# Shift and scale vectors of a trunk layer: weight blocks as the stationary operand of an unsplit fp32 product

## The chip, the core and the metric

The kernel runs on one core of a Trainium2 chip. The metric is the device time of one execution in microseconds (us). TensorE multiplies, VectorE (DVE) and ScalarE (ACT) do elementwise work, GpSimd (POOL) some of it too, and SyncE (SP) issues most of the loads from memory.

## The reference, cut to what matters

One trunk layer over two groups of tokens: 128 context tokens under the condition `c_ctx`, and 512 latent tokens under `c`. Six vectors of 1024 channels come from each condition, and the first two of them shift and scale the first normalised input:

```
mod = silu(cond) @ ada_w + ada_b          # (2, 1024) @ (1024, 6 * 1024)
sh1, sc1, gt1, sh2, sc2, gt2 = split(mod, 6)
h = rms_norm(x, norm_g[0]) * (1 + sc1) + sh1
y = mixers(h @ w_in) @ w_out
x = x + gt1 * rms_norm(y, norm_g[1])
h = rms_norm(x, norm_g[2]) * (1 + sc2) + sh2
y = (silu(gate) * val) @ ffn_down         # val, gate from a conv over h @ ffn_up
x = x + gt2 * rms_norm(y, norm_g[3])
```

All is float32. `sh1` and `sc1` are 2 x 2048 numbers, and need 8 MB of `ada_w`.

## The kernel before, in words

Tokens stand in 5 tiles of 128. To keep float32 accuracy at the speed of a rounded type (fp32r), a weight block is **split**: ScalarE copies it from RAW to WHI (rounded), VectorE subtracts and leaves the rest in WLO, and TensorE multiplies by both parts. Loads, splits and products go through one ring of 4 slots (`RING`), in units of 512 KB (a slot of 128 x 1024). SyncE loads a unit when its slot of RAW is free: for a split unit when both halves of the split before are done (`wait_raw`), for an unsplit one (`raw_unit`, the units of kind "ada") when TensorE has read it.

Every engine walks the same list of steps, `PLAN`, which opens with `HEAD_STEPS` (line 60) and goes on with `MIX_STEPS`; what an engine does at a step is in its own `mix`, and it works strictly in this order. Before each step ScalarE and VectorE first split all units up to a goal computed ahead (`split_to(goal[...])`, lines 458 to 476), so a split stands in their queue ahead of the step's own work.

The steps of the opening:

- `pos`: TensorE spreads the rows of the position table (4 fp32 products with an 8-row stationary operand, line 1538).
- `xs` g: ScalarE squares and sums token tile g, VectorE scales it into XN. `xt` g: TensorE transposes it (8 transposes of 128 x 128, line 1557), ScalarE copies it to Y (line 784).
- `consts`: TensorE transposes small tables (lines 1546 to 1551), VectorE copies them out (lines 1121 to 1124).
- `ad` i, i from 0 to 3: the 512 columns i of shift and scale, from 4 units (each two of the eight 128-row chunks of the contraction). The two conditions are the stationary operand here (CONDHL, high and low parts, zeros up to 128 columns), and the halves of the weights move through, 512 columns at a time: 32 products (line 1465), which sum up in PSUM to rows of 4 x 512.
- `rows` i: VectorE copies these rows to MODROW (line 1033), TensorE turns them to columns with 4 products of 2 columns each (line 1475), and VectorE adds the bias into MODC (line 1019). After `rows` 3, AMOD is made (line 1010) and `mod1` is signalled.

Then ScalarE and VectorE shift and scale Y chunk by chunk (lines 751 and 1306) and split it to Hhi and Hlo (lines 894 and 1334), and `first_tiles` (line 1499) multiplies the chunks by the units `q` 0 and `q` 1 as they come. From there on TensorE is nearly always busy with the mixers, the output projection and the feed-forward part. The later steps `ad` 4 to 11 and `ada` are of the same kind and are not touched.

Of the kernel before, what the change touches and what calls it, by code (L numbers as in the profile page):

```python
# [26 lines left out]
BF16 = mybir.dt.bfloat16  # L27
ALU = mybir.AluOpType
ACT = mybir.ActivationFunctionType

P = 128
D = 1024
KC = D // P
# [11 lines left out]
RING = 4  # L45
# [11 lines left out]

HEAD_STEPS = [("pos", 0), ("xs", 0), ("ad", 0), ("xs", 1), ("consts", 0), ("ad", 1), ("xt", 0), ("rows", 0), ("xs", 2),  # L60
              ("xt", 1), ("xs", 3), ("ad", 2), ("rows", 1), ("xt", 2), ("xs", 4), ("xt", 3), ("rows", 2), ("xt", 4),
              ("ad", 3), ("rows", 3)]
MIX_STEPS = [
# [78 lines left out]
def plan_pairs(loops):  # L142
# [12 lines left out]

    turn = 0
    for s in PLAN:
        if s[0] in ("B", "C", "xs", "pos"):
            continue
        if s[0] in ("consts", "xt"):  # L160
            use(s, 3 if s[0] == "consts" else 2 + s[1] % 2, 1)
            continue
        use(s, turn % 2, readers.get(s[0], 1))
        turn += 1
# [15 lines left out]
def hybrid_trunk_layer(nc, x_prompt, x_sample, state_C, state_n, state_m, c, c_ctx, norm_g, ada_w, ada_b, w_in,  # L180
# [22 lines left out]
    with ExitStack() as ctx:  # L203
# [30 lines left out]
        ONES = sb("ONES", [P, P])  # L234
        MODC = sb("MODC", [P, 6 * KC, 2])
        BCOL = sb("BCOL", [P, 6 * KC])
        SCOL = sb("SCOL", [P, 44])
        FW = sb("FW", [P, 3, 2 * FT])
        AMOD = sb("AMOD", [P, 2, 2, KC])
# [162 lines left out]
            return SLOT if UNITS[n][0] == "vg" else D  # L402

        def raw_unit(n):
            return UNITS[n][0] == "ada"

        def is_split(n):

# [49 lines left out]
        for at_, (stage, s) in enumerate(ALL):  # L458
# [11 lines left out]
                    break  # L470
                n += 1
            goal[at_] = n
        goal[0] = 2
        first = UPTO[("ad", 3)]
        for at_, n in ((PLAN.index(("ad", 3)), first + 1), (PLAN.index(("rows", 3)), first + 2)):
            goal[at_] = n
        UP_STEP = len(PLAN) + len(PLAN_OUT)
        goal[UP_STEP - 1] = UP0 + AHEAD

# [240 lines left out]
        def _(act):  # L720
# [161 lines left out]
            for at_, s in enumerate(PLAN):  # L882
                if at_ == len(HEAD_STEPS):

                    act.wait_ge(mod1, 1)
                    for g in range(TILES - 2, TILES):
                        wait_copied(act, ("xt", g))
                    modulate(0)
                    for k in range(KC):
                        if k % 2:  # L890
                            act.wait_ge(h_dve, k // 2 + 1)
                        else:
                            act.wait_ge(h_act, k // 2 + 1)
                        act.activation(Hhi[:, k, :], Y[:, k, :], ACT.Copy).then_inc(h_hi, 1)
                        if k % 2 == 0 and k + 2 < KC:
                            modulate(k + 2)
                split_to(goal[at_])
                if s == ("o", 1):
                    chunks_to(3)
                mix(s)  # L900
# [74 lines left out]
        def _(dve):  # L975
# [38 lines left out]

            def shift_scale(s):

                t = wait_filled(dve, s)
                b, n = AD_BLOCKS[s[1]][0], len(AD_BLOCKS[s[1]])
                dve.tensor_tensor(MODC[:, b:b + n, :], t[:, 0:2 * n].rearrange("p (m g) -> p m g", g=2),
                                  BCOL[:, b:b + n].unsqueeze(2).to_broadcast([P, n, 2]), ALU.add)\  # L1020
                    .then_inc(drained[USE[s][0]], 1)
                if b + n in (2 * KC, 5 * KC):
                    wait_copied(dve, s)
                    modulation(int(b > 2 * KC))
# [72 lines left out]
            def mix(s):  # L1097
                kind, n = s
                if kind == "ada":
                    ada(s, n)  # L1100
                elif kind == "ad":
                    take_rows(s, P * len(AD_BLOCKS[n]), ("rows", n))
                elif kind == "rows":
                    shift_scale(s)
# [218 lines left out]
            for at_, s in enumerate(PLAN):  # L1323
                if at_ == len(HEAD_STEPS):

                    dve.wait_ge(mod1, 1)
                    for g in range(TILES - 2, TILES):
                        wait_copied(dve, ("xt", g))
                    modulate(1)
                    for k in range(KC):  # L1330
                        if k % 2 == 0 and k + 3 < KC:
                            modulate(k + 3)
                        dve.wait_ge(h_hi, k + 1)
                        dve.tensor_tensor(Hlo[:, k, :], Y[:, k, :], Hhi[:, k, :].bitcast(F32), ALU.subtract)\
                            .then_inc(h_lo, 1)
                split_to(goal[at_])
                if s == ("o", 1):
                    chunks_to(3)
# [103 lines left out]
        def _(pe):  # L1442
            def ada(key, first):

                t = wait_free(pe, key)
                for q in range(4):
# [4 lines left out]
                                         start=(q == 0 and k == 0), stop=(q == 3 and k == 1))  # L1451
                    last.then_inc(ada_used if q < 3 else filled[USE[key][0]], 1)

            def split_rows(s):

                t = wait_free(pe, s)
# [30 lines left out]
            def first_tiles():  # L1487

                steps = [("q", i) for i in range(2)]
                tiles = [wait_free(pe, s) for s in steps]  # L1490
                for s in steps:
                    wait_split(pe, UPTO[s] - 1)
                for k in range(KC):
                    pe.wait_ge(h_lo, k + 1)
                    for s, t in zip(steps, tiles):
                        slot = (UPTO[s] - 1) % RING
                        for n, (w, h) in enumerate(((WHI, Hhi), (WHI, Hlo), (WLO, Hhi))):
                            for half in range(2):
# [25 lines left out]
            def mix(s):  # L1524
                kind, n = s
                if kind == "ada":
                    ada(s, UPTO[s] - 4)
                elif kind == "ad":
                    split_rows(s)
                elif kind == "p2":  # L1530
                    piece2(s, ("ada", n))
                elif kind == "rows":
                    columns(s)
                elif kind == "pos":
                    pe.wait_ge(pool_made, 10)
# [286 lines left out]
```

## Time and profile before

| | |
|---|---|
| median of 3 runs | 903.47 us (903.39 to 909.05) |
| the profiled execution's own time | 897.62 us |
| its span in the profile | 895.9 us |
| TensorE (PE) busy | 851.8 us, 95% of the span |
| VectorE busy | 531.6 us, 59% |
| ScalarE busy | 357.0 us, 40% |
| TensorE busy in the first of 40 slices (0 to 22.4 us), in tenths | 5 |

The span runs from the first instruction to the last. PE is TensorE multiplying, PEld TensorE loading a stationary operand, which overlaps. An fp32 product that is not a transpose shows as two instructions of each (L1475: 32 products, 64 instructions); below, each of the two is called a pass. The duration of one matmul holds its latency: in a stream, the distance from start to start tells what it costs. The column PEclk is the clock granted to TensorE, 1.00 for 2.4 GHz and 0.50 for 1.2 GHz; the records of it begin at 27.9 us, so that a 1.00 before that is no measurement, and the distances of the products tell the level there.

### The profile page before, as it was taken

What the parts mean: (1) busy time and instruction counts of PE and PEld (TensorE: products, weight loads), DVE (VectorE), ACT (ScalarE), POOL (GpSimd) and SP (SyncE); (2) the same over time, 40 slices, a digit from 0 to 9 for tenths busy, and PEclk for the clock granted to TensorE, in tenths of its full rate; (3) what the DMA queues carried; (4) which work ended last, traced back from release to release, by engine and by line L of the source; (5) the groups of instructions that cost most, each with busy time, mean ns of one, the idle gap of its engine ahead of it and who ended that gap; (6) DMA issues with size and microseconds to landing.
All of it is one profiled execution on the core that took longest, in us unless ns stands there. A gap on an engine that the chain in (4) does not pass through costs nothing.

```text
span 895.9 us, 13277 instructions
## 1 busy us (share of the span) xinstructions
PE 851.8 (95%) x5019; PEld 747.2 (83%) x5019; DVE 531.6 (59%) x763; ACT 357.0 (40%) x566; POOL 70.2 (8%) x94
## 2 busy tenths in 40 slices
PE   5779989999999999989999999999999999999996
PEld 2569978889886678767999999999999967888785
DVE  3963285677566574778655555555555555434854
ACT  5673342321221143666434343443424443334642
POOL 4820000000000002630000000000000000000000
PEclk9979998999999899999999999999999999999999
DMA  8663113373323158336322312223132144332662
GB/s 287 219 176 104 54 44 107 94 85 111 95 71 117 45 192 275 136 94 190 93 73 69 94 57 84 70 70 94 49 91 70 47 150 155 118 130 106 196 200 98
DMA packets 97919, 103.22 MB, mean 115 GB/s; under 512 B 6383, under 2 KB 79247, under 8 KB 97751
## 3 DMA queue, kind: packets, MB, share of 16 engines
q1 hardware_dynamic: 93959, 94.74, 34.8%
q0 software_dynamic: 2064, 6.23, 2.4%
q10 hardware_dynamic: 1856, 1.71, 0.8%
q8 instruction: 26, 0.43, 0.2%
q14 instruction: 14, 0.11, 0.0%
HBM read 99.91 MB, written 2.75 MB: 115 GB/s over the span
## 4 chain that ended last, share of the span: by engine, by line
PE 86%; DVE 7%; ACT 3%; issue 3%; DMA 1%; DVEq 0%; ACTq 0%; SPq 0%
PE PAIR L1510 46%; PE PAIR L1707 21%; PE PAIR L1450 3%; DVE WLO L995 2%; PE PAIR L1499 2%; PE PAIR L1465 2%; PE PAIR L1520 2%; PE PAIR L1669 2%; PE PAIR L1664 2%; PE PAIR L1647 1%; PE PAIR L1630 1%; PE PAIR L1678 1%; ACT WHI L747 1%; PE PAIR L1636 1%; PE PAIR L1538 1%
## 5 line engine op out<-in xcount | busy, mean ns | idle before, releaser
L1510 PE MATMUL PAIR<-Hhi,WHI 128*128 128x320 f32 x928 | 216.4, 311 | 4.8 <-DVE SA L1156 3.8
L1510 PE MATMUL PAIR<-Hhi,WLO 128*128 128x320 f32 x928 | 214.7, 310 | 0.0
L1510 PE MATMUL PAIR<-Hlo,WHI 128*128 128x320 f32 x928 | 214.5, 310 | 0.0
L995 DVE TENSOR_TENSOR WLO<-RAW,WHI 128x1024 fp32r<-128x1024 f32 (+1 forms) x115 | 144.1, 1265 | 54.4 <-ACT WHI L747 53.6
L1510 PEld LDWEIGHTS PAIR<-Hhi,WHI 128*128 128x128 f32 x928 | 156.2, 189 | 7.0 <-DVE SA L1156 4.0
L1510 PEld LDWEIGHTS PAIR<-Hlo,WHI 128*128 128x128 f32 x928 | 156.6, 188 | 0.0
L1510 PEld LDWEIGHTS PAIR<-Hhi,WLO 128*128 128x128 f32 x928 | 156.3, 188 | 0.0
L747 ACT ACTIVATE WHI<-RAW 128x1024 fp32r<-128x1024 f32 (+1 forms) x115 | 118.8, 1048 | 28.5 <-DMA RAW<-in_ada_w_dram 8.2
L1707 PE MATMUL PAIR<-WHI,ASHI 128*128 128x512 f32 x300 | 94.9, 397 | 4.9 <-DVE ASLO L1319 4.0
L1707 PE MATMUL PAIR<-WHI,ASLO 128*128 128x512 f32 x300 | 94.9, 398 | 0.0
L1707 PE MATMUL PAIR<-WLO,ASHI 128*128 128x512 f32 x300 | 94.6, 397 | 0.0
L954 ACT ACTIVATE UP<-PAIR 128x128 f32<-128x128 f32 x132 | 36.5, 350 | 139.6 <-PE PAIR L1510 139.6
L1416 DVE SCALAR_TENSOR_TENSOR CV<-UP,FW,CV 128x642 f32<-128x642 f32 x88 | 78.2, 888 | 12.9 <-DVE CV L1412 1.7
L1412 DVE TENSOR_SCALAR CV<-UP,FW 128x642 f32<-128x642 f32 x44 | 24.5, 556 | 88.1 <-ACT UP L954 86.9
L1707 PEld LDWEIGHTS PAIR<-WHI,ASHI 128*128 128x128 f32 x300 | 56.2, 189 | 20.3 <-issue 5.5
L1707 PEld LDWEIGHTS PAIR<-WLO,ASHI 128*128 128x128 f32 x300 | 57.0, 190 | 13.7
L1707 PEld LDWEIGHTS PAIR<-WHI,ASLO 128*128 128x128 f32 x300 | 56.7, 189 | 13.3
L1404 DVE TENSOR_TENSOR WLO<-RAW,WHI 128x1024 fp32r<-128x1024 f32 x44 | 53.8, 1222 | 14.8 <-ACT WHI L948 14.4
L879 ACT ACTIVATE ASHI<-ACTF 128x386 fp32r<-128x386 f32 (+1 forms) x44 | 20.4, 470 | 78.9 <-PE PAIR L1707 78.9
L1319 DVE TENSOR_TENSOR ASLO<-ACTF,ASHI 128x386 fp32r<-128x386 f32 (+1 forms) x44 | 21.4, 492 | 43.8 <-ACT ASHI L879 43.8
L948 ACT ACTIVATE WHI<-RAW 128x1024 fp32r<-128x1024 f32 x44 | 46.8, 1063 | 0.1
L1465 PE MATMUL PAIR<-WHI,CONDHL 128*128 128x256 f32 (+1 forms) x96 | 33.9, 376 | 10.0 <-DVE WLO L995 9.8
(222 smaller groups left out, 929.4 us busy)
## 6 DMA issues: line engine op xcount, KB each, us to landing
RAW<-in_ada_w_dram SPq DMA_DIRECT2D x48, 512.0 KB, 4.1
RAW<-in_ffn_up_dram SPq DMA_DIRECT2D x44, 512.0 KB, 3.7
RAW<-in_ffn_down_dram SPq DMA_DIRECT2D x44, 512.0 KB, 3.4
RAW<-in_w_in_dram SPq DMA_DIRECT2D x20, 512.0 KB, 4.5
RAW<-in_w_out_dram SPq DMA_DIRECT2D x16, 512.0 KB, 4.7
out_dram<-X SPq DMA_DIRECT2D x5, 512.0 KB, 5.7
X<-in_x_sample_dram POOLq DMA_DIRECT2D x4, 512.0 KB, 8.0
XSA<-in_x_sample_dram ACTq DMA_DIRECT2D x2, 512.0 KB, 6.2
```

The costliest lines, as they stand in the source:

```text
L747: act.activation(WHI[:, u % RING, 0:width(u)], RAW[:, u % RING, 0:width(u)], ACT.Copy)\
L948: act.activation(WHI[:, u % RING, 0:D], RAW[:, u % RING, 0:D], ACT.Copy).then_inc(hi_split, 1)
L954: last = act.activation(UP[:, q, r, o:o + b - a], PAIR[pair][:, a:b], ACT.Copy)
L995: dve.tensor_tensor(WLO[:, u % RING, 0:w], RAW[:, u % RING, 0:w], WHI[:, u % RING, 0:w].bitcast(F32), ALU.subtract).then_inc(lo_split, 1)
L1319: dve.tensor_tensor(ASLO[:, m % 3, 0:w], src, ASHI[:, m % 3, 0:w].bitcast(F32), ALU.subtract)\
L1404: dve.tensor_tensor(WLO[:, u % RING, 0:D], RAW[:, u % RING, 0:D], WHI[:, u % RING, 0:D].bitcast(F32), ALU.subtract).then_inc(lo_split, 1)
L1412: dve.tensor_scalar(CV[:, q, r, :], UP[:, q, r, 0:AW], FW[:, 0, bass.ds(f, 1)], None, ALU.mult)\
L1416: dve.scalar_tensor_tensor(out=CV[:, q, r, :], in0=UP[:, q, r, k:k + AW], scalar=FW[:, k, bass.ds(f, 1)], in1=CV[:, q, r, :], op0=ALU.mult ...
L1450: last = pe.matmul(t[0:4, 0:512], COND[:, 2 * q + k, :], RAW[:, u % RING, 512 * k:512 * k + 512], start=(q == 0 and k == 0), stop=(q == 3 ...
L1465: last = pe.matmul(t[:, 0:w], CONDHL[:, c:c + P], part[:, u % RING, w * k:w * k + w], start=(q == 0 and k == 0 and part is WHI), stop=(q = ...
L1510: last = pe.matmul(t[:, 512 * half:512 * half + HALF], w[:, n_or_slot, cols(k)], h[:, k, HALF * half:HALF * half + HALF], start=(k == 0 an ...
L1707: last = pe.matmul(t[:, c0:c0 + 512], a[:, m % 3, o:o + P], w[:, u % RING, c0:c0 + 512], start=(k == 0 and n == 0), stop=(k == last_k and ...
```

## The change

The units of `ad` 0 to 3 are no longer split. The weights become the stationary operand: each 128 x 128 block of RAW is loaded into TensorE, and the two condition columns move through it (N = 2), as a plain fp32 product that starts and stops in columns of its own in PSUM (`direct_columns`). That makes 8 products per unit, 32 per step, 128 in all. The result is a column already, in 8 parts, so VectorE sums the parts (`tensor_reduce`) and adds the bias; the copy to MODROW and TensorE's step `rows` are gone. RAW's slots are now freed by TensorE. The splits of the units `q` 0 and `q` 1 are moved behind `mod1`. The list of steps is reordered.

```diff
-HEAD_STEPS = [("pos", 0), ("xs", 0), ("ad", 0), ("xs", 1), ("consts", 0), ("ad", 1), ("xt", 0), ("rows", 0), ("xs", 2),
-              ("xt", 1), ("xs", 3), ("ad", 2), ("rows", 1), ("xt", 2), ("xs", 4), ("xt", 3), ("rows", 2), ("xt", 4),
+RAW_AD = 4
+HEAD_STEPS = [("pos", 0), ("xs", 0), ("ad", 0), ("xs", 1), ("consts", 0), ("xt", 0), ("rows", 0), ("xs", 2), ("ad", 1),
+              ("xt", 1), ("rows", 1), ("xs", 3), ("xt", 2), ("ad", 2), ("rows", 2), ("xs", 4), ("xt", 3), ("xt", 4),
               ("ad", 3), ("rows", 3)]
...
         def raw_unit(n):
-            return UNITS[n][0] == "ada"
+            return UNITS[n][0] == "ada" or UNITS[n][0] == "ad" and UNITS[n][1] < RAW_AD
...
-        goal[0] = 2
-        first = UPTO[("ad", 3)]
-        for at_, n in ((PLAN.index(("ad", 3)), first + 1), (PLAN.index(("rows", 3)), first + 2)):
-            goal[at_] = n
+        first = UPTO[("ad", RAW_AD - 1)]
+        for at_ in range(len(HEAD_STEPS)):
+            goal[at_] = first
...
# ScalarE, behind the opening
+                    split_to(first + 1)
                     act.wait_ge(mod1, 1)
...
                         act.activation(Hhi[:, k, :], Y[:, k, :], ACT.Copy).then_inc(h_hi, 1)
+                        split_to(first + 2)
...
# VectorE, shift_scale (step rows)
+                raw = s[1] < RAW_AD
+                if raw:
+                    s = ("ad", s[1])
                 t = wait_filled(dve, s)
                 b, n = AD_BLOCKS[s[1]][0], len(AD_BLOCKS[s[1]])
+                if raw:
+                    link(dve.tensor_reduce(MSUM[:, :, :], t[:, 0:2 * n * KC].rearrange("p (k m g) -> p m g k", k=KC, m=n),
+                                           AX.X, ALU.add))
+                    t = MSUM[:, :, :].rearrange("p m g -> p (m g)")
                 dve.tensor_tensor(MODC[:, b:b + n, :], t[:, 0:2 * n].rearrange("p (m g) -> p m g", g=2),
...
# VectorE, behind the opening
                     dve.wait_ge(mod1, 1)
                     for g in range(TILES - 2, TILES):
                         wait_copied(dve, ("xt", g))
+                    split_to(first + 1)
                     modulate(1)
...
                         dve.tensor_tensor(Hlo[:, k, :], Y[:, k, :], Hhi[:, k, :].bitcast(F32), ALU.subtract)\
                             .then_inc(h_lo, 1)
+                        split_to(first + 2)
...
# TensorE
+            def direct_columns(s):
+
+                t = wait_free(pe, s)
+                n = len(AD_BLOCKS[s[1]])
+                per = KC // n
+                for q in range(n):
+                    u = UPTO[s] - n + q
+                    pe.wait_ge(raw_in[u % RING], raw_count(u))
+                    for k in range(per):
+                        for m in range(n):
+                            o = P * (n * k + m)
+                            c = 2 * (n * (per * q + k) + m)
+                            last = pe.matmul(t[:, c:c + 2], RAW[:, u % RING, o:o + P], COND[:, per * q + k, 0:4:2],
+                                             start=True, stop=True)
+                    last.then_inc(ada_used if q < n - 1 else filled[USE[s][0]], 1)
...
                 steps = [("q", i) for i in range(2)]
                 tiles = [wait_free(pe, s) for s in steps]
-                for s in steps:
-                    wait_split(pe, UPTO[s] - 1)
                 for k in range(KC):
                     pe.wait_ge(h_lo, k + 1)
                     for s, t in zip(steps, tiles):
+                        if k == 0:
+                            wait_split(pe, UPTO[s] - 1)
...
-                elif kind == "ad":
+                elif kind == "ad" and n < RAW_AD:
+                    direct_columns(s)
+                elif kind == "ad":
                     split_rows(s)
...
-                elif kind == "rows":
+                elif kind == "rows" and n >= RAW_AD:
                     columns(s)
```

What is left out of it passes over the steps `rows` 0 to 3 when PSUM pairs are dealt out, and gives MSUM its place.

The order of TensorE's instructions around the second step `ad`, before:

```order
L1465 MATMUL PAIR<-WHI,CONDHL 128x512
L1465 MATMUL PAIR<-WLO,CONDHL 128x512
L1557 MATMUL PAIR<-IDENT,XN 128x128 x8
L1475 MATMUL PAIR<-SELHL,MODROW 128x2 x4
L1557 MATMUL PAIR<-IDENT,XN 128x128 x8
L1465 MATMUL PAIR<-WHI,CONDHL 128x512
L1465 MATMUL PAIR<-WLO,CONDHL 128x512
```

and TensorE's whole opening with the change, up to the first product of `first_tiles`:

```order
L1569 MATMUL PAIR<-POS_112,SELR 128x512 x4
L1479 MATMUL PAIR<-COND,RAW 128x2 x32
L1577 MATMUL PAIR<-IDENT,SMALL 128x44
L1578 MATMUL PAIR<-IDENT,BROWS 128x48
L1580 MATMUL PAIR<-IDENT,FROWS 128x44 x3
L1582 MATMUL PAIR<-IDENT,WS 128x128 x4
L1588 MATMUL PAIR<-IDENT,XN 128x128 x8
L1479 MATMUL PAIR<-COND,RAW 128x2 x32
L1588 MATMUL PAIR<-IDENT,XN 128x128 x16
L1479 MATMUL PAIR<-COND,RAW 128x2 x32
L1588 MATMUL PAIR<-IDENT,XN 128x128 x16
L1479 MATMUL PAIR<-COND,RAW 128x2 x32
```

The 128 products of 512 moving columns are gone, and so are the 16 of line 1475; 128 products of 2 moving columns stand in four runs of 32, and the transposes of the token tiles stand between the runs.

The order of VectorE's instructions at the end of the opening, before:

```order
L995 TENSOR_TENSOR WLO<-RAW,WHI 128x1024 x2
L1033 COPY MODROW<-PAIR 4x512
L995 TENSOR_TENSOR WLO<-RAW,WHI 128x1024
L1019 TENSOR_TENSOR MODC<-PAIR,BCOL 128x8
L1010 SCALAR_TENSOR_TENSOR AMOD<-MODC,SCOL 128x8 x2
L1306 TENSOR_SCALAR Y<-Y,AMOD,MODC 128x128
L1306 TENSOR_SCALAR Y<-Y,AMOD,MODC 128x512
L1306 TENSOR_SCALAR Y<-Y,AMOD,MODC 128x128
L1306 TENSOR_SCALAR Y<-Y,AMOD,MODC 128x512
L1334 TENSOR_TENSOR Hlo<-Y,Hhi 128x640 x2
```

and with the change:

```order
L1027 TENSOR_REDUCE MSUM<-PAIR 128x8
L1030 TENSOR_TENSOR MODC<-MSUM,BCOL 128x8
L1014 SCALAR_TENSOR_TENSOR AMOD<-MODC,SCOL 128x8 x2
L999 TENSOR_TENSOR WLO<-RAW,WHI 128x1024
L1317 TENSOR_SCALAR Y<-Y,AMOD,MODC 128x128
L1317 TENSOR_SCALAR Y<-Y,AMOD,MODC 128x512
L1317 TENSOR_SCALAR Y<-Y,AMOD,MODC 128x128
L1317 TENSOR_SCALAR Y<-Y,AMOD,MODC 128x512
L1346 TENSOR_TENSOR Hlo<-Y,Hhi 128x640
L999 TENSOR_TENSOR WLO<-RAW,WHI 128x1024
L1346 TENSOR_TENSOR Hlo<-Y,Hhi 128x640
```

The copy to MODROW is gone, and the two splits of `q` have moved from ahead of AMOD to behind it: one ahead of the first scaling of Y, one between the first and the second Hlo.

## Rows read from the trace of the kernel before

**Rows 1.** The page: the chain that ended last, share of the span by engine.
```profile
PE 86%; DVE 7%; ACT 3%; issue 3%; DMA 1%; DVEq 0%; ACTq 0%; SPq 0%
```

**Rows 2.** The same chain in order of time, 0 to 75: start, us, what.
```profile
5.88 7.20 PE PAIR L1538 x8
...
22.64 2.28 DVE WLO L995
...
41.41 1.22 DVE WLO L995
...
53.40 1.24 DVE WLO L995
...
61.17 13.90 PE PAIR L1499 x80
```

**Rows 3.** Timeline, TensorE's opening: start, us, engine, line, out<-in, shapes, count.
```profile
13.00 0.29 PEld L1465 LDWEIGHTS PAIR<-WHI,CONDHL 128*128 128x128 f32 x1 [1.50 <-issue]
...
14.02 0.63 PE L1465 MATMUL PAIR<-WHI,CONDHL 128*128 128x512 f32 x1
...
24.77 0.18 PEld L1546 LDWEIGHTS PAIR<-IDENT,SMALL 44*128 44x128 f32 x1 [0.65 <-issue]
...
25.46 1.11 PE L1551 MATMUL PAIR<-IDENT,WS 128*128 128x128 f32 x4
26.16 0.34 PEld L1465 LDWEIGHTS PAIR<-WHI,CONDHL 128*128 128x128 f32 x1
...
33.28 0.40 PE L1465 MATMUL PAIR<-WLO,CONDHL 128*128 128x512 f32 x1
...
33.98 1.04 PE L1557 MATMUL PAIR<-IDENT,XN 128*128 128x128 f32 x8
...
43.80 1.05 PE L1475 MATMUL PAIR<-SELHL,MODROW 4*128 4x2 f32 x8
44.78 3.54 PE L1557 MATMUL PAIR<-IDENT,XN 128*128 128x128 f32 x16
48.25 1.10 PE L1475 MATMUL PAIR<-SELHL,MODROW 4*128 4x2 f32 x8
```

**Rows 4.** Groups of TensorE by shape: count, busy us, mean ns of one.
```profile
L1475 PE MATMUL PAIR<-SELHL,MODROW 4*128 4x2 f32 x64 | 9.1, 251 | 1.2 <-DVE MODROW L1033 1.2
```

**Rows 5.** Windows: length, busy us of PE, PEld, DVE, ACT, POOL; PEclk, DMA share, GB/s.
```profile
41.50:44.90 3.40, 2.23 (x13) 1.76 (x14) 3.40 (x4) 2.01 (x3) 2.92 (x6) 1.00 0.29 63
44.50:45.00 0.50, 0.50 (x6) 0.48 (x6) 0.50 (x2) 0.00 (x0) 0.50 (x1) 0.97 0.81 254
45.00:48.30 3.30, 3.30 (x17) 2.97 (x15) 1.69 (x3) 1.65 (x2) 3.30 (x8) 0.50 1.03 301
48.00:48.50 0.50, 0.50 (x4) 0.26 (x2) 0.00 (x0) 0.50 (x1) 0.50 (x2) 0.62 1.16 345
58.70:65.40 6.70, 4.23 (x16) 4.26 (x17) 5.26 (x11) 6.67 (x12) 0.00 (x0) 0.50 0.54 152
```

**Rows 6.** Timeline, VectorE and TensorE around the end of the opening.
```profile
49.33 0.87 DVE L1116 TENSOR_SCALAR XN<-XSA,STAT 128x1024 f32<-128x1024 f32 x1
...
56.51 1.20 DVE L995 TENSOR_TENSOR WLO<-RAW,WHI 128x1024 fp32r<-128x1024 f32 x1
...
57.72 0.17 DVE L1019 TENSOR_TENSOR MODC<-PAIR,BCOL 128x8 f32<-128x8 f32 x1
57.92 0.24 DVE L1010 SCALAR_TENSOR_TENSOR AMOD<-MODC,SCOL 128x8 f32<-128x8 f32 x2
...
58.20 1.51 DVE L1306 TENSOR_SCALAR Y<-Y,AMOD,MODC 128x128 f32<-128x128 f32 x4
...
60.20 0.83 DVE L1334 TENSOR_TENSOR Hlo<-Y,Hhi 128x640 fp32r<-128x640 f32 x1 [0.48 <-ACT Hhi L894]
```

**Rows 7.** DMA issues of 0 to 62: count, KB each, median us to landing.
```profile
RAW<-in_ada_w_dram SPq DMA_DIRECT2D x16, 512.0 KB, 4.9
...
XSB<-in_x_sample_dram SPq DMA_DIRECT2D x2, 512.0 KB, 10.3
```

More of the change, by code:

```diff
@@ L29 @@
 ACT = mybir.ActivationFunctionType
+AX = mybir.AxisListType
 P = 128
@@ L157, in plan_pairs @@
     for s in PLAN:
-        if s[0] in ("B", "C", "xs", "pos"):
+        if s[0] in ("B", "C", "xs", "pos") or s[0] == "rows" and s[1] < RAW_AD:
             continue
@@ L236, in hybrid_trunk_layer @@
         BCOL = sb("BCOL", [P, 6 * KC])
+        MSUM = sb("MSUM", [P, 4, 2])
         SCOL = sb("SCOL", [P, 44])
@@ L1100, in mix @@
                     ada(s, n)
-                elif kind == "ad":
+                elif kind == "ad" and n >= RAW_AD:
                     take_rows(s, P * len(AD_BLOCKS[n]), ("rows", n))
```

## The prediction

> **What bounds the kernel now.** First the page's account of the chain that ended last [rows 1]: 86% of the span is TensorE, so what delays TensorE delays the end. Read in order of time [rows 2], the chain shows that the opening is the exception: it runs through TensorE's position products from 5.88 to 13.08, and after that mostly through VectorE's splits (WLO at 22.64, at 41.41 and at 53.40, and the ScalarE copies ahead of them) until `first_tiles` starts at 61.17; from there it stays on TensorE. So the change is worth what it does to one moment: AMOD ready, at 58.16 (57.92 + 0.24) [rows 6], and TensorE's start 3 us later. In what follows I ask when that moment comes if each product runs as its nearest row says.
>
> **The level of the clock in the opening.** The same fp32r product lasts 0.63 us at 14.02 and 0.40 us at 33.28 [rows 3]: TensorE begins at the lower level (1.2 GHz). The position products, back to back for 7.2 us with 8 rows in use [rows 2], did not lift it, for the 0.63 follows them. Four transposes took 1.11 us at 25.46, eight of the same shape 1.04 us at 33.98 [rows 3], so the rise lies between. Later the clock fell just before 45.0 (0.97 in the half microsecond before, 0.50 after) [rows 5]; before that fall TensorE was busy 2.23 of 3.40 us, the last 1.05 us of it with the eight passes of line 1475 that move two columns [rows 3, 5]. It rose again in the window 48.00 to 48.50, whose mean of 0.62 puts it at 48.38 [rows 5], after 3.5 us of nothing but transposes [rows 3].
>
> **What is removed.** 16 ScalarE copies and 16 VectorE subtractions ahead of the products, and 128 products of 512 columns. On the chain this was the waiting for splits. VectorE's copy to MODROW and TensorE's four small products go too, at each step. All of that no longer stands between a landed unit and its product, so TensorE can go through the opening without a pause; the time then is the sum of TensorE's own work.
>
> **What is added: 256 passes.** 128 fp32 products, each of two passes, and each pass loads a new stationary operand of 128 columns to move two columns. The nearest row is line 1475, also fp32 with 128 stationary and 2 moving columns: 64 instructions for 32 products [rows 4], eight passes in 1.05 us with a latency of 0.25, which is (1.05 - 0.25) / 7 = 0.114 us a pass at the upper level [rows 3, 4]. Its stationary operand has 4 rows, the new one has 128; I take the load to cost the same. At the lower level there are two bounds. The transposes go from (1.04 - 0.25) / 7 = 0.113 to (48.25 - 44.78) / 16 = 0.217 us apiece [rows 3], a factor of 1.9, which makes 0.217 of a pass too; full scaling is a factor of 2, or 0.228. The one row that touches it is line 1475 at 48.25: 1.10 instead of 1.05 us, when the clock rose at 48.38, that is after 0.13 us [rows 3, 5]; full scaling would have cost 0.065 more, it cost 0.05, so some 0.75 of it, and a pass of 0.20. Between 0.20 and 0.228 I take **0.21 us**. The floor is no dependence at all, 0.114.
>
> Which level? I take the **lower** one for all four blocks. The position products leave it low, and the new stream begins behind them; the eight passes of two columns at 43.80 stand right before a fall [rows 3, 5], while full products and transposes stand before both rises. Against it: line 1475 and the position products used 4 and 8 rows, the new blocks use 128, and no row of this trace has a long run of weight loads at full rows.
>
> Between the blocks stand transposes, and the trace says that transposes alone can lift the clock (45.00 to 48.38) [rows 5]. Two runs of 16 stand before the third and fourth block. A lift that lasted through the following block would save 64 x (0.21 - 0.114) = 6.1 us; I count none, since the two-column passes at 43.80 ended in a fall, and keep up to 12.3 us for the lower end. The Trainium skill, "TensorE: Matmul & The Clock Gate", Part 4, says that the upper clock does not engage in transpose mode; by that rule no lift could come, and the sum would stand at its value without one. The row at 48.38 shows a lift after transposes alone, so the trace disagrees with the page, and the measurement decides.
>
> **The sum, at the lower level.** TensorE's first product after the position products stands at 13.00 [rows 3].
> - 256 passes x 0.21: 53.8.
> - The transposes of `consts`: 26.16 - 24.77 = 1.4 [rows 3].
> - 40 transposes of tokens x 0.217: 8.7.
> - The latency of the last pass: 0.25 [rows 4].
> - VectorE: the reduction of 64 numbers a partition, which the trace does not have, between the 0.17 of line 1019 (8 numbers) and the 0.83 of line 1334 (640) [rows 6], nearer the first: 0.25; the addition 0.17; AMOD 0.24; hand-overs 0.1: together 0.76.
>
> AMOD is ready at 13.0 + 53.8 + 1.4 + 8.7 + 0.25 + 0.76 = 77.9 instead of 58.16: 19.7 later.
> - Behind it, the first split of `q` now stands ahead of VectorE's scaling: 1.20 us [rows 6], of which VectorE had 0.48 idle before its first Hlo [rows 6]: 0.7 later. The second split stands behind the first Hlo, while TensorE works on the first chunk of `q` 0, and costs nothing; were it late, `q` 1 would wait, by no more than its 1.20.
>
> Total **+20.4 us**. Nothing in the rest of the kernel gives it back, since the chain is TensorE's own from 61.17 on [rows 1, 2].
>
> What I cost at nothing. The loads: a unit now keeps its slot until TensorE has read it, 16 passes or 3.4 us; four slots make 13.4 us against 4.9 from issue to landing [rows 7]. The token tiles: squares and scaling have lost the splits from their queues and come earlier; only the last XN stands on VectorE behind the step `rows` 2, for 0.25 + 0.17 + 0.87 and a reciprocal, some 1.5 us, which the eight transposes of tile 3 (8 x 0.217 = 1.7 us) cover; at the upper level they would take 0.9 and leave 0.6 uncovered. The rise for `first_tiles` from the lower level: before, the clock was at 0.50 there as well [rows 5].
>
> On the profiled execution's own 897.6 us this gives 918.0; that execution was 5.85 us below the median of the runs. The forecast is against the median: 903.5 + 20.4 = 923.9, so **924 us**.
>
> **The rivals.**
>
> *The stream of loads lifts the clock (not slower).* Place: the four blocks on TensorE. If 128 rows of weights loaded without pause count as work, the clock rises within the first block and stays. Then 13.0 + 64 x 0.21 + 192 x 0.114 + half the 1.4 + 40 x 0.113 + 0.25 + 0.76 + 0.6 = 55.1 and, with the 0.7 behind AMOD, -2.4: 901 us; if it rose early in the first block, up to 6 less, 895. It decides from a mean pass of 0.13 us downward (0.21 - 20.4 / 256), which only the upper level gives. For it: TensorE would never be idle. Against it: the rows on the level above. Chance 0.16.
>
> *The pass costs the same at both levels (not slower).* Lower level, but 0.114: 256 x 0.096 = 24.6 less, -4.2, 899 us. Against it: the 0.05 of the row at 48.25. Chance 0.05. The Trainium skill, "TensorE: Matmul & The Clock Gate", section on LDWEIGHTS, gives 128 columns / 1.2, which is 107 ns, for a load whatever the clock; by that figure the estimate would be 256 x 0.107 = 27.4 us, and the time 897.5. The trace's 0.114 at the upper level is close to it, the slower row at 48.25 speaks against it.
>
> *The constants come late (slower still).* SyncE issues the constants behind the loads of units 4 and 5, which now wait until TensorE has read units 0 and 1, at 13.0 + 32 x 0.21 = 19.7; the last of them is issued some 2 us later and lands 4.9 to 10.3 us after that [rows 7], at 26.6 to 32.0, where TensorE wants them at 26.4. I took 0.2 for nothing, since the queues are emptier than when the 10.3 was seen. At worst +5.6: 929 us. A load of a full 128-row operand that costs more than the 4-row one would show here too. Chance 0.05.
>
> That the change does not do what it says can be left out: the instruction order shows the 128 products and no split in the opening.
>
> **How the numbers follow.** The forecast, lower level throughout or nearly, has 0.72; its own range is 908 to 930 (a pass of 0.20 or 0.228 is -2.6 or +4.6, lifts by the transposes up to -12.3). The two cases that end at 895 to 903 have 0.21, the late constants 0.05, and 0.02 is left for a gain that I do not see. For the range I reach down to 900, which takes in the middle of the first rival, and up to 930. A difference of 1%, 9.0 us, is about what a measurement of this kernel can tell. Slower by more than that: 0.66 of the forecast (0.06 lie under 912.5) and the late constants, 0.71. Within it: 0.06 and most of the two rivals, 0.25. Faster: 0.04.
>
> **What would show it.** In the changed kernel's profile: eight passes of the two-column product in 1.7 us (0.21) or in 0.9 (0.114); PEclk at 0.50 from 30 to 75 us, perhaps with a piece of 1.00 behind a run of transposes; TensorE's stationary loads without a pause from 13 us on; AMOD near 78, and the first product of `first_tiles` near 82 instead of 61.17. AMOD before 58 would make the prediction wrong and its step on the clock, or that on the pass, the one that failed; a pause of TensorE before `consts` would point to the third rival.

## The result, and the profile after

| | before | after |
|---|---|---|
| median | 903.43 us (4 runs, 902.98 to 909.05) | 918.16 us (4 runs, 916.42 to 924.54) |
| the profiled execution's own time | 897.62 us | 924.54 us |
| its span | 895.9 us | 922.8 us |

The change made the kernel slower: the ratio is 1.015, with a 95% interval of 1.010 to 1.021. That is +14.7 us on the medians, where +20.4 was forecast; 918.16 lies in the range of 900 to 930. The following rows are of the changed kernel's profiled execution, each group against its counterpart before the prediction.

The page, shares of the chain that ended last, against [rows 1]:

```profile
PE 89%; DVE 6%; ACT 2%; issue 2%; DMA 1%; DVEq 0%; ACTq 0%; SPq 0%
```

The same chain in order of time (start, us, what), against [rows 2]:

```profile
5.68 7.19 PE PAIR L1569 x8
12.87 13.74 PE PAIR L1479 x64
...
77.46 0.24 DVE MSUM L1027
...
78.20 1.23 DVE WLO L999
...
81.85 16.35 PE PAIR L1528 x96
```

TensorE's share went up by three points and those of VectorE and ScalarE went down: the splits are gone from the opening's chain. From 5.68 to 77.4 it now holds TensorE alone, product after product without a gap, and TensorE's own work is longer than the waits that it replaced.

The timeline of TensorE (start, us, line, out<-in, shapes, count), against [rows 3]:

```profile
12.80 13.81 PE L1479 MATMUL PAIR<-COND,RAW 128*128 128x2 f32 x64
26.55 0.33 PE L1577 MATMUL PAIR<-IDENT,SMALL 44*128 44x44 f32 x1
...
29.86 13.65 PE L1479 MATMUL PAIR<-COND,RAW 128*128 128x2 f32 x64
43.36 3.65 PE L1588 MATMUL PAIR<-IDENT,XN 128*128 128x128 f32 x16
46.81 13.65 PE L1479 MATMUL PAIR<-COND,RAW 128*128 128x2 f32 x64
...
63.77 13.65 PE L1479 MATMUL PAIR<-COND,RAW 128*128 128x2 f32 x64
81.85 0.87 PE L1528 MATMUL PAIR<-Hhi,WHI 128*128 128x320 f32 x2 [4.42 <-DVE Hlo L1346]
```

The blocks take the same time (a quarter each of the 54.8 us below), so the level is the same from the first to the last. A pass costs (13.65 - 0.25) / 63 = 0.213 us; the transposes between the blocks cost (46.81 - 43.36) / 16 = 0.216, which is the price of the lower level in [rows 3]. No row in brackets stands before `consts` at 26.55: the constants were there.

The groups of the new line (count, busy us, mean ns of one), against [rows 4]:

```profile
L1479 PE MATMUL PAIR<-COND,RAW 128*128 128x2 f32 x256 | 54.8, 351 | 0.0
L1479 PEld LDWEIGHTS PAIR<-COND,RAW 128*128 128x128 f32 x256 | 55.1, 333 | 1.5 <-issue 1.5
```

256 passes, 54.8 us: the whole price of the change stands in these two rows, and idle time is none. [Rows 5] has no counterpart, since this execution's clock records begin at 86.36, with a rise inside `first_tiles`; ahead of that the distances of the products tell the level.

VectorE at the end of the opening, against [rows 6]:

```profile
77.46 0.23 DVE L1027 TENSOR_REDUCE MSUM<-PAIR 128x8 f32<-128x64 f32 x1 [15.67 <-PE PAIR L1479]
77.72 0.17 DVE L1030 TENSOR_TENSOR MODC<-MSUM,BCOL 128x8 f32<-128x8 f32 x1
77.92 0.24 DVE L1014 SCALAR_TENSOR_TENSOR AMOD<-MODC,SCOL 128x8 f32<-128x8 f32 x2
78.20 1.23 DVE L999 TENSOR_TENSOR WLO<-RAW,WHI 128x1024 fp32r<-128x1024 f32 x1
```

AMOD is ready at 77.92 + 0.24 = 78.16 instead of 58.16. VectorE had nothing to do for 15.67 us before the last reduction: the engine that bounded the opening now waits for TensorE.

The DMA issues of 0 to 82, against [rows 7]:

```profile
RAW<-in_ada_w_dram SPq DMA_DIRECT2D x16, 512.0 KB, 3.8
```

A unit lands in 3.8 us instead of 4.9. TensorE needs 3.4 us for one (13.65 / 4), so a slot that it has read has three units, 10.2 us, until it is wanted again, and no row of the four blocks has a wait in brackets: the loads bound nothing.

### The profile page after: what moved, and what is told of

It reads as the page before. It is cut to its first block, busy times and chain, and to the rows that moved or that the text cites. A ratio compares the mean times of both kernels' runs of the same rounds, so it can differ in the third digit from the quotient of the medians.

```text
span 922.8 us, 13511 instructions
## 1 busy us (share of the span) xinstructions
PE 890.1 (96%) x5179; PEld 792.3 (86%) x5179; DVE 508.2 (55%) x747; ACT 341.2 (37%) x550; POOL 63.8 (7%) x94
## 4 chain that ended last, share of the span: by engine, by line
PE 89%; DVE 6%; ACT 2%; issue 2%; DMA 1%; DVEq 0%; ACTq 0%; SPq 0%
PE PAIR L1539 45%; PE PAIR L1738 20%; PE PAIR L1479 6%; PE PAIR L1463 2%; PE PAIR L1528 2%; PE PAIR L1549 2%; PE PAIR L1700 2%; PE PAIR L1695 2%; DVE WLO L999 1%; PE PAIR L1494 1%; PE PAIR L1678 1%; PE PAIR L1661 1%; PE PAIR L1588 1%; PE PAIR L1667 1%; PE PAIR L1709 1%
## 5 line engine op out<-in xcount | busy, mean ns | idle before, releaser
L999 DVE TENSOR_TENSOR WLO<-RAW,WHI 128x1024 fp32r<-128x1024 f32 (+1 forms) x99 | 122.4, 1242 | 43.0 <-ACT WHI L749 42.4
L749 ACT ACTIVATE WHI<-RAW 128x1024 fp32r<-128x1024 f32 (+1 forms) x99 | 102.6, 1048 | 23.0 <-DMA RAW<-in_w_in_dram 12.2
L1425 DVE TENSOR_SCALAR CV<-UP,FW 128x642 f32<-128x642 f32 x44 | 24.4, 556 | 86.5 <-ACT UP L958 85.3
L1738 PEld LDWEIGHTS PAIR<-WHI,ASLO 128*128 128x128 f32 x300 | 57.1, 190 | 13.6
L1417 DVE TENSOR_TENSOR WLO<-RAW,WHI 128x1024 fp32r<-128x1024 f32 x44 | 53.8, 1223 | 14.7 <-ACT WHI L952 14.4
L1479 PEld LDWEIGHTS PAIR<-COND,RAW 128*128 128x128 f32 x256 | 55.1, 333 | 1.5 <-issue 1.5
L1479 PE MATMUL PAIR<-COND,RAW 128*128 128x2 f32 x256 | 54.8, 351 | 0.0
L881 ACT ACTIVATE ASHI<-ACTF 128x386 fp32r<-128x386 f32 (+1 forms) x44 | 20.4, 470 | 81.4 <-PE PAIR L1738 81.4
```

Of the source, the lines that this page charges most:

```text
L749: act.activation(WHI[:, u % RING, 0:width(u)], RAW[:, u % RING, 0:width(u)], ACT.Copy)\
L881: act.activation(ASHI[:, m % 3, 0:w], src, ACT.Copy).then_inc(act_hi, 1)
L999: dve.tensor_tensor(WLO[:, u % RING, 0:w], RAW[:, u % RING, 0:w], WHI[:, u % RING, 0:w].bitcast(F32), ALU.subtract).then_inc(lo_split, 1)
L1417: dve.tensor_tensor(WLO[:, u % RING, 0:D], RAW[:, u % RING, 0:D], WHI[:, u % RING, 0:D].bitcast(F32), ALU.subtract).then_inc(lo_split, 1)
L1425: dve.tensor_scalar(CV[:, q, r, :], UP[:, q, r, 0:AW], FW[:, 0, bass.ds(f, 1)], None, ALU.mult)\
L1479: last = pe.matmul(t[:, c:c + 2], RAW[:, u % RING, o:o + P], COND[:, per * q + k, 0:4:2], start=True, stop=True)
```

## The experiments

Times with an interval have a run of the kernel before on the same chip beside them. "Unaltered" is the changed kernel itself.

### Is it the operand that moves, or that the splits went?

**moving_rows**: the weights stay unsplit fp32, but move, 512 columns at a time, and the conditions are the stationary operand. The step `rows` (MODROW, line 1475 before) is back, and a few steps of the list stand in another order for it (not shown).

```diff
-                        for m in range(n):
-                            last = pe.matmul(t[:, c:c + 2], RAW[:, u % RING, o:o + P], COND[:, per * q + k, 0:4:2],
-                                             start=True, stop=True)
+                        last = pe.matmul(t[0:4, 0:512], COND[:, per * q + k, :], RAW[:, u % RING, 512 * k:512 * k + 512],
+                                         start=(q == 0 and k == 0), stop=(q == n - 1 and k == per - 1))
```

> The same unsplit fp32 weights, but as the moving operand: 8 products of 512 columns per block with the conditions as the stationary operand, then rows to columns as before the change. Each block has 16 passes of 512 columns; the position products took 0.85 us for such a pass at the lower clock, so 13.7 us a block, the same as 64 passes of 0.213. Theory (the two-column passes leave the clock low): here the clock rises in the first block, the later ones take some 7 us, AMOD near 55 us, 20 to 25 us below the changed kernel and 0 to 5 below the kernel before. Rival (the clock has nothing to do with what moves; fp32 products cost what they cost): 13.7 us for each block, AMOD near 80 us, as slow as the changed kernel.

Measured: 907.53 us, ratio 1.004 (1.002 to 1.006). TensorE's timeline in moving_rows:

```profile
12.89 9.33 PE L1476 MATMUL PAIR<-RAW,COND 128*4 128x512 f32 x16
25.93 0.30 PE L1574 MATMUL PAIR<-IDENT,SMALL 44*128 44x44 f32 x1 [3.71 <-DMA WS<-in_gmlp_ws_dram]
...
31.13 8.74 PE L1476 MATMUL PAIR<-RAW,COND 128*4 128x512 f32 x16
...
42.84 7.03 PE L1476 MATMUL PAIR<-RAW,COND 128*4 128x512 f32 x16
...
52.82 7.03 PE L1476 MATMUL PAIR<-RAW,COND 128*4 128x512 f32 x16
```

The same weights take 7.03 us a block at the upper level, against 13.65: the first two blocks are longer since the clock rises within them. AMOD came at 62.15, not near 55, and the kernel is 0.4% slower than the one before instead of faster, for a reason that the bracket names: with a shorter first block TensorE waited 3.71 us for the constants, and the clock had fallen by the time that it went on (the second block's 8.74). That is the mechanism of the prediction's third rival, in another kernel.

What the two operands cost at one level can be told too. From start to start, a pass of 512 columns takes 0.853 us at the lower level and 0.429 at the upper (both in the first block of moving_early, below), so a block of 16 is 13.65 or 6.9 us; 64 passes of two columns are 64 x 0.213 = 13.6 or 64 x 0.112 = 7.2 us (0.112: warm_burst, below). At the same level they cost about the same: what separates 13.65 from 7.03 is the level that each stream leaves.

**moving_early**: moving_rows, with the seven constants' loads in one piece right behind the first four units.

```diff
-                    for dst, src in consts[4 * (n - RING):4 * (n - RING) + 4]:
+                    for dst, src in consts:
```

> moving_rows with the seven loads of constants issued right after the first four units instead of behind units 4 and 5. In moving_rows TensorE waited 3.71 us for the last of them (WS) before consts, the clock fell, and the second block began at the lower level. Theory (that wait and the fall behind it are what is missing): no wait before consts, no fall, second to fourth block some 7 us each, AMOD near 54 us against 62.2 in moving_rows and 58.2 in the kernel before; ratio to before 0.993 to 0.998. Rival (the ring of loads cannot feed a unit every 1.7 us, or the token tiles are late): the blocks have waits in them and AMOD stays at 58 to 62, ratio 1.00 or more.

Measured: 900.11 us, ratio 0.995 (0.993 to 0.998). TensorE's timeline, the row of AMOD and two windows of moving_early (stretch, length, busy us of PE, PEld, DVE, ACT, POOL, PEclk, DMA share, GB/s):

```profile
12.68 8.95 PE L1475 MATMUL PAIR<-RAW,COND 128*4 128x512 f32 x16
21.56 0.25 PE L1573 MATMUL PAIR<-IDENT,SMALL 44*128 44x44 f32 x1
...
24.43 7.03 PE L1475 MATMUL PAIR<-RAW,COND 128*4 128x512 f32 x16
...
57.41 0.87 PE L1524 MATMUL PAIR<-Hhi,WHI 128*128 128x320 f32 x2 [4.16 <-DVE Hlo L1345]
```
```profile
53.49 0.24 DVE L1013 SCALAR_TENSOR_TENSOR AMOD<-MODC,SCOL 128x8 f32<-128x8 f32 x2
```
```profile
16.60:54.00 37.40, 35.88 (x141) 13.75 (x139) 11.40 (x25) 12.48 (x21) 24.05 (x39) 1.00 0.75 234
54.20:57.40 3.20, 0.00 (x0) 0.02 (x1) 3.20 (x7) 3.17 (x6) 0.00 (x0) 0.50 0.86 219
```

No wait at 21.56, AMOD at 53.73, the first product at 57.41: 3.8 us ahead of the kernel before, and 4.3 us in the times (the ratio's 0.48% of 905). The clock is at the upper level from block 1 until TensorE has nothing to do. So unsplit weights are worth something once the constants' loads stand ahead of units 4 and 5; without that (moving_rows) they were not, and no run moves these loads in the kernel before. It is the other choice of the stationary operand, with the level that it leaves, that costs 81.85 - 57.41 = 24.4 us: the changed kernel did not wait for its constants.

**moving3_split1**: moving_early with the last of the four blocks split as before (`RAW_AD = 3`, and the splits' goals set for it).

```diff
-RAW_AD = 4
+RAW_AD = 3
```

> moving_early with the last block split as before the change (32 fp32r products of 512 columns, 3.7 us at the upper clock instead of 6.9), its four splits behind the third token transposes on ScalarE and VectorE. If the last block is bound by TensorE, AMOD comes 2 to 3 us earlier than in moving_early. If it is bound by its units' landing and their splits one after the other, 0 to 1 us, or later.

Measured: 898.82 us, ratio 0.994 (0.991 to 0.996). TensorE's timeline in moving3_split1:

```profile
46.65 0.47 PE L1493 MATMUL PAIR<-WHI,CONDHL 128*128 128x512 f32 x1 [1.41 <-DVE WLO L1001]
...
49.37 0.50 PE L1493 MATMUL PAIR<-WHI,CONDHL 128*128 128x512 f32 x1 [0.48 <-DVE WLO L1001]
...
57.68 0.87 PE L1527 MATMUL PAIR<-Hhi,WHI 128*128 128x320 f32 x2 [4.16 <-DVE Hlo L1348]
```

Waits for the splits are back, AMOD stands at 54.00 against 53.73, and the first product at 57.68 against 57.41: the second case of the expectation, no better than moving_early in the opening. The two versions cannot be told apart by their intervals; both are below the kernel before by less than 1%, and below the changed one.

### Does the stream of two-column passes hold the clock?

**warm_burst**: five fp32 products of 512 columns with full rows ahead of block 1, whose results nobody reads.

```diff
+                    for _ in range(5 if u == 0 else 0):
+                        pe.matmul(t[:, 512:1024], IDENT[:, :], RAW[:, 0, 0:512], start=True, stop=True)
```

> The changed kernel with 5 fp32 products of 512 columns at full rows put ahead of the first block (their result is not read): 10 passes, 8.5 us at the lower clock, less when it rises within. Theory (two-column passes do not hold the clock): it is at the upper level when the block begins, passes of about 0.112 us for a few us, then it falls within the first or second block and passes are 0.213 again; AMOD at 78 to 84 us. Rival (they hold it, and only the position products with their 8 rows left it low): 0.112 in all four blocks, AMOD near 57 us.

Measured: 915.94 us (one execution). TensorE's timeline in warm_burst, then windows of it, with the columns as above:

```profile
12.71 6.12 PE L1476 MATMUL PAIR<-RAW,IDENT 128*128 128x512 f32 x10
18.67 9.95 PE L1481 MATMUL PAIR<-COND,RAW 128*128 128x2 f32 x64
...
46.03 10.54 PE L1481 MATMUL PAIR<-COND,RAW 128*128 128x2 f32 x64
```
```profile
16.00:22.60 6.60, 6.60 (x43) 5.07 (x42) 3.31 (x4) 2.83 (x5) 6.60 (x6) 1.00 0.29 87
22.80:32.80 10.00, 9.72 (x49) 9.58 (x48) 1.51 (x6) 0.38 (x1) 8.81 (x21) 0.50 0.76 241
...
46.70:49.90 3.20, 3.20 (x30) 3.20 (x31) 0.92 (x2) 2.50 (x5) 0.00 (x0) 1.00 0.21 36
50.20:60.20 10.00, 10.00 (x49) 10.00 (x49) 1.22 (x4) 1.10 (x2) 0.00 (x0) 0.50 0.61 193
```

The products of 512 columns lifted the clock, and it fell at 22.7 inside block 1, with TensorE and its loads busy all the time: the stream did not hold it, and in the four blocks of the changed kernel it did not lift it. What the expectation did not have: the clock rose again behind each run of transposes, and each time fell within the block that followed, which took 10.54 us instead of 13.65. AMOD came at 71.16 for that, 6.8 us ahead of the earliest that was expected.

**half_products**: only the even chunks of the contraction.

```diff
-                    for k in range(per):
+                    for k in range(0, per, 2):
```

> The changed kernel with every second product left out (only the even ones of the eight 128-row chunks of the contraction are multiplied, so shift and scale are wrong): 128 passes instead of 256. Theory (passes set the opening one for one): AMOD 27 us earlier than 78.2, less 2 to 3 us because the constants, whose loads stand behind units 4 and 5 on SyncE, then come late: 51 to 54 us. Rival (something else is next to bind soon, the ring of loads or the token tiles): AMOD at 60 or later.

Measured: 892.5 us (one execution). Its timeline, TensorE and then ScalarE:

```profile
13.15 6.99 PE L1479 MATMUL PAIR<-COND,RAW 128*128 128x2 f32 x32
...
26.36 3.85 PE L1479 MATMUL PAIR<-COND,RAW 128*128 128x2 f32 x32
...
51.38 0.87 PE L1528 MATMUL PAIR<-Hhi,WHI 128*128 128x320 f32 x2 [6.78 <-DVE Hlo L1346]
```
```profile
46.55 1.06 ACT L749 ACTIVATE WHI<-RAW 128x1024 fp32r<-128x1024 f32 x1 [4.87 <-DMA RAW<-in_w_in_dram]
```

Half the passes make block 1 half as long (6.99), at the price forecast for the lower level; in the later blocks rises behind the transposes took off more, and AMOD stood at 45.30, 5.7 us ahead of the earliest that was expected. The number of passes and the level set the opening. The last row is the next bound: AMOD was there, and the first product had to wait for `q` 0, which landed at 46.5.

### Do the transposes' rises explain +14.7 instead of +20.4?

**after_again**, **after_look** and **after_look2** are unaltered, to see more executions.

> The changed kernel unaltered, for a second trace and a narrower interval. Theory (TensorE's 256 passes at the lower clock set the opening): a pass of 0.21 us again, AMOD near 78 us unless the clock is lifted in the opening; every block of 64 passes at the upper clock takes 6 us off. Ratio to before 1.015 to 1.023, which is +14 to +21 us. Rival (the profiled execution was unusual, and the timed ones, 6 us shorter, ran the opening as before): ratio 1.00 to 1.01.

> The changed kernel unaltered, one more trace. Two traces of it showed the opening at the lower clock throughout and 920 to 924.5 us, while its timed runs lay mostly at 912 to 918. Theory (in those the token transposes lift the clock, as they did three times in warm_burst and in half_products): with a lift, 30 passes at 0.112 in the block behind it, 3 us less each, AMOD at 69 to 75; without one AMOD near 78 again. Rival (the 6 us lie behind the opening): AMOD near 78 in a run of 912 to 918 us too.

> The changed kernel unaltered, one more trace, to catch an execution of 912 to 918 us. Theory (lifts in the opening make the difference): AMOD near 78 and some 920 to 925 us without a lift, or 3 us less for each lift. Rival (the difference lies behind the opening): AMOD near 78 at 912 to 918 us.

Measured: after_again 916.89 us, ratio 1.015 (1.010 to 1.019); the other two 921.93 and 924.82 (one execution each). All three traces show the lower level through the whole opening and the first product at 81.91, 81.91 and 81.83: nothing of a rise in them, while most of the untraced executions took 912 to 918. None of the traced ones lay there, so these traces decide nothing between the theory and the rival.

**after_shift**: one product of 512 columns ahead of block 1, to move everything behind it.

```diff
+                    for _ in range(1 if u == 0 else 0):
+                        pe.matmul(t[:, 512:1024], IDENT[:, :], RAW[:, 0, 0:512], start=True, stop=True)
```

> The changed kernel with one fp32 product of 512 columns ahead of the first block (two passes, 1.7 us at the lower clock; its result is not read), so that all later runs of transposes stand 1.7 us later. Theory (whether a run of 16 transposes, 3.5 us, lifts the clock depends on when it falls): one or two lifts here, each making about 30 passes of the block behind it 0.112 us long and saving 3 us: AMOD at 73.5 to 77 instead of 78.2 + 1.7 = 79.9. Rival (transposes lift the clock only where full products ran before them, as in warm_burst): no lift, AMOD at 79.9.

Measured: 926.54 us (one execution); the first product of `first_tiles` at 83.53, 1.7 later, and no rise. The shift brought none, as this run's rival said; but the rival's reason falls with after_pair below, which has a rise with no full-row product of 512 columns ahead of it.

**short_runs** and **after_pair** (unaltered), on the same chip: short_runs puts half of each of the blocks 2, 3 and 4 ahead of the transposes of tiles 0, 2 and 4, so that the long runs of transposes are cut.

```diff
-                    direct_columns(s)
+                    direct_columns(s, range(0 if n == 0 else 2, 4))
...
                 elif kind == "xt":
+                    if n in (0, 2, 4):
+                        direct_columns(("ad", n // 2 + 1), range(2))
```

> The same products and transposes as the changed kernel, in another order on TensorE: half of each of the blocks 2, 3 and 4 (two units, 32 passes) stands ahead of the transposes of tiles 0, 2 and 4, so that no more than eight token transposes stand in a row, 1.7 us at the lower level, instead of 16 (3.65 us) or of the constants' and eight. Theory (in the executions that lie at 912 to 918 the clock rises behind the long runs of transposes, each time for some 3.4 us, which no trace of the changed kernel has caught): without long runs no rise comes, and the median goes up by 3 to 9 us against the unaltered change of the same call, to 919 to 926, with a mean granted clock of 0.975 to 0.985, since nothing is recorded ahead of the first product of first_tiles. Rival (the rises have nothing to do with the runs of transposes, or the 6 us lie behind the opening): the median and the mean clocks are those of the unaltered change within 2 us. In the trace, both: blocks at 0.213 a pass, AMOD near 78.

> The changed kernel, unaltered, on the same chip as short_runs, for the comparison: a median of 915 to 919 and mean granted clocks mostly of 0.957 to 0.966, as in its earlier executions; its profile at the lower level through the whole opening, with the first product of first_tiles at 81.9.

Measured: short_runs 921.71 us (920.09 to 926.71), ratio 1.021 (1.017 to 1.024); after_pair 919.26 us (915.82 to 921.82), ratio 1.017 (1.013 to 1.021). The mean granted clocks of short_runs are 0.976 to 0.983 in all six executions, as expected; of after_pair three are 0.963 to 0.966 (915.82 to 918.51 us) and three 0.981 to 0.983 (920.01 to 921.82). And this time the trace of the unaltered kernel holds a rise, against what was expected of it. Its timeline of TensorE, and windows:

```profile
43.49 3.28 PE L1588 MATMUL PAIR<-IDENT,XN 128*128 128x128 f32 x16
46.61 10.87 PE L1479 MATMUL PAIR<-COND,RAW 128*128 128x2 f32 x64
...
78.85 0.88 PE L1528 MATMUL PAIR<-Hhi,WHI 128*128 128x320 f32 x2 [4.42 <-DVE Hlo L1346]
```
```profile
46.30:49.60 3.30, 3.30 (x32) 3.30 (x31) 0.92 (x2) 3.27 (x6) 0.00 (x0) 1.00 0.17 52
49.80:57.30 7.50, 7.50 (x36) 7.50 (x37) 0.00 (x0) 0.31 (x2) 0.00 (x0) 0.50 0.66 205
```

The upper level from the end of the transposes on, the lower one from 49.7, the third block 2.8 us shorter, and the first product at 78.85 instead of 81.9: one rise is worth 3.0 us. The clock's records then begin at 46.2 and not at 86, so that the lower level behind it is recorded: an execution's mean granted clock of 0.957 to 0.966 is taken below as the mark of at least one rise in the opening, one near 0.98 as that of none. One trace shows what the mark stands for; in the other nine executions that have it, it is inferred. In short_runs, where no run of transposes is longer than (36.51 - 34.77) = 1.7 us, the timeline shows:

```profile
34.77 1.95 PE L1590 MATMUL PAIR<-IDENT,XN 128*128 128x128 f32 x8
36.51 6.83 PE L1479 MATMUL PAIR<-COND,RAW 128*128 128x2 f32 x32
...
70.22 6.83 PE L1479 MATMUL PAIR<-COND,RAW 128*128 128x2 f32 x32
81.46 0.87 PE L1528 MATMUL PAIR<-Hhi,WHI 128*128 128x320 f32 x2 [4.42 <-DVE Hlo L1346]
```

The same passes at 0.213 throughout, and no execution with the mark. The step between the two medians (2.5 us) is less than the 3 to 9 that were expected, since half of after_pair's executions had no rise either, and the intervals overlap: the times alone decide nothing. The marks speak for the theory: nine of the 19 executions of the unaltered change are without one, and at that rate six of six would come by chance in one case of 90. Of the 19, the ten with the mark have a median of 916.1 us and the nine without it 921.8.

## Why the prediction was right

The sign, the mechanism and the opening were right; the total was 5.7 us too high, 3.6 of them by one term that was named and counted at nothing, and 2 that stay open.

- **The level.** The lower one for the four blocks: measured so in every trace of the unaltered change but for 3.4 us in one of them. The stream of full-row loads is no work that lifts or holds the clock (warm_burst); the first rival falls.
- **The pass.** 0.21 was taken, 0.213 measured; at the upper level 0.112 (in warm_burst, from start to start), against 0.114 of the 4-row operand. That the load of 128 rows costs as much as that of 4 was assumed and holds. The Trainium skill, "TensorE: Matmul & The Clock Gate", section "Step-by-step: what each phase is for", says that the time of a load goes by the columns and not by the rows; the trace agrees, with these two numbers. The second rival (the same price at both levels) falls with the 0.213.
- **The other terms.** The transposes 0.216 (0.217 taken), the reduction 0.23 (0.25), AMOD at 78.16 (77.9), +20.0 instead of +19.7. From AMOD to TensorE's start 3.69 us instead of 3.01: the moved split cost 0.68 (0.7). The start at 81.85 instead of 61.17 is +20.7, against a forecast of +20.4.
- **The constants.** Not late, as taken, but only just: the last of them landed at 25.92 and TensorE turned to them at 26.55. With a shorter block 1 they were late (moving_rows, half_products).
- **What was mis-sized: the lifts by the transposes, "I count none".** The trace of before had shown such a rise [rows 5], the prediction kept it for the lower end at up to 6.1 us each, and set it to nothing on the strength of the fall at 45.0. The runs: one rise is worth 3.0 us, since it ends 3.4 us later inside the block, and by the marks about half of the executions have one or more. The median of all 19 is 918.2, 3.6 us below the 921.8 of those without. The Trainium skill, "TensorE: Matmul & The Clock Gate", Part 4, says that the upper clock does not engage in transpose mode; the row of after_pair at 46.30 and the prediction's own reading of 48.38 disagree with it, and the measurement decides.
- **What is left, 2 us.** Executions without a rise stand 18.4 us above before's 903.4, not 20.7. The 20.7 is the difference of two traces, and the one of before is a rare execution: 897.62 us at a mean granted clock of 0.980, while the 52 others that were recorded beside the experiments took 900.64 to 912.51 us at 0.961 to 0.975. Its stretch behind the first product of `first_tiles` (span less start) is 834.7 us, while five traces of the unaltered change take from 836.4 to 841.3; from trace to trace the change cost 924.54 - 897.62 = 26.9 us. The forecast put the opening of this one trace on the median of the others. That the median execution of before starts `first_tiles` later than 61.17 would explain the 2 us, and no run shows it: there is no second trace of before. Why one execution has a rise and the next has not is open too: the order of the work is the same, and the shift by 1.7 us did not bring one.
- **Slips that changed nothing.** Line 1465 has 16 products a step and 64 in the opening (4 units of two chunks, by two halves; the trace of before has 64), not 32 and 128 as the text ahead of the prediction and the prediction say, and moving3_split1's last block has 16. A slot has three units' time until it is wanted again, 10.2 us, and not the 13.4 of four. No term of the sum uses either.

## What to carry to other kernels

Before a thin operand (two columns) is made the moving one, price both ways at the level of the clock that the stream itself will leave: here 64 passes with a load of 128 columns each cost 13.65 us a block and 16 passes of 512 columns 7.03, and nearly all of that is the level, for at either level the two cost about the same (13.6 and 13.65, 7.2 and 6.9); the moved weights lifted the clock and held it, the moved conditions did neither. An engine that no longer waits is no gain by itself; add up what it does instead, as one sum from the last moment that does not move. And when a bound goes, look at what had been hidden by it: the constants' loads, then the landing of `q` 0. Before a median is forecast from one trace, compare that execution's time and granted clock with those of the untraced ones.

## What was not expected of the hardware

- TensorE at 100% by the profile (PE and PEld 10.00 of 10.00 us in the window 50.20 to 60.20 of warm_burst) kept the lower level, while products with four stationary and 512 moving columns lifted it within block 1 and kept it until TensorE ran out of work (moving_early, 16.60 to 54.00).
- An fp32 pass that loads 128 columns and moves two takes 0.213 us at the lower level and 0.112 at the upper, a factor of 1.9; one that moves 512 columns takes 0.853 and 0.429, about four times as much at either level.
- The same program has executions with a rise in the opening and others without; one trace need not show what the median holds.
